# Feed-forwards of a two-block network: the tokens' high and low parts pass side by side in one matmul of 512 columns

### What is the reference?

```python
def swiglu(h, w_gate, w_up, w_down):
    return (jax.nn.silu(h @ w_gate) * (h @ w_up)) @ w_down
...
    for l in range(DEPTH):
        h = rms_norm(x, ffn1_norm[l])
        x = x + 0.5 * swiglu(h, ffn1_w_gate[l], ffn1_w_up[l], ffn1_w_down[l])
        ...
        h = rms_norm(x, ffn2_norm[l])
        x = x + 0.5 * swiglu(h, ffn2_w_gate[l], ffn2_w_up[l], ffn2_w_down[l])
```

### What was edited?

The tokens' high and low parts, XTh and XTl, become two halves of one tile XT of 512 columns per chunk. From unit 2 of each feed-forward on, gate and up have a bank of their own. The high part of the weights meets all 512 columns in one matmul, so that the bank's left half holds high with high and its right half high with low; the low part of the weights meets the high tokens and is added to the left half. ScalarE copies the right half to memory (PARTS), and VectorE adds it to the left one, for the gate and for the up product. Units 0 and 1 are as before.

```diff
@@ -146,11 +146,12 @@
         self.FH, self.FL = hid_r[:, 0:3, :], hid_r[:, 3:6, :]
         self.BIG = sb("BIG", [P, 32768], F32)
         self.H = sb("H", [P, 2, 1024], F32)
-        self.XTh = sb("XTh", [P, 8, 256], FR)
 
         with nc.sbuf_tensor("ROWS", [P, 4, 512], BF) as self.ROWS1:
             pass
-        self.XTl = sb("XTl", [P, 8, 256], FR)
+
+        self.XT = sb("XT", [P, 8, 512], FR)
+        self.XTh, self.XTl = self.XT[:, :, 0:256], self.XT[:, :, 256:512]
         self.RAW = sb("RAW", [P, NRAW, 1024], F32)
         self.WH = sb("WH", [P, NHALF, 512], FR)
         self.WL = sb("WL", [P, NHALF, 512], FR)
@@ -242,6 +243,12 @@
         if name not in self.landed:
             self.landed[name] = self.sem("ld_" + name)
         return self.landed[name], 16
+
+    def ffn_banks(self, f):
+
+        if f < 2:
+            return self.B[4 + f][:, 0:256], self.B[4 + f][:, 256:512]
+        return (self.B[6], self.B[7]) if f % 2 == 0 else (self.B[4], self.B[5])
 
     def views(self):
         pairs = lambda x, n: x.rearrange("p (c n) -> p c n", c=n)
@@ -309,7 +316,8 @@
 
         t = self.ffn = Tiles()
         ar = Arena(big, 30208)
-        t.GR, t.SG, t.HID = (pairs(ar(512), 2) for _ in range(3))
+        t.GR, t.SG, t.UP, t.HID = (pairs(ar(512), 2) for _ in range(4))
+        t.PARTS = pairs(big[:, 28800:29824], 4)
 
         t = self.mix = Tiles()
         ar = Arena(big, 4096)
@@ -502,6 +510,20 @@
                 self.mm(out, wh[:, w], c.XTh[:, cc, :], cc == 0, False)
                 self.mm(out, wh[:, w], c.XTl[:, cc, :], False, False)
                 t = self.mm(out, wl[:, w], c.XTh[:, cc, :], False, cc == 7)
+            t.then_inc(*c.used.mark(j))
+            self.pace.tick()
+
+    def wide_cols(self, key, ps):
+
+
+        c = self.c
+        for half in range(2):
+            j, wh, wl = self.half(key)
+            for a in range(4):
+                cc = half * 4 + a
+                w = slice(a * 128, a * 128 + 128)
+                self.mm(ps[:, :], wh[:, w], c.XT[:, cc, :], cc == 0, cc == 7, loose=True)
+                t = self.mm(ps[:, 0:256], wl[:, w], c.XTh[:, cc, :], False, cc == 7, loose=True)
             t.then_inc(*c.used.mark(j))
             self.pace.tick()
 
@@ -997,10 +1019,15 @@
         self.pace.fg.append(self.roots(stage))
         unit = lambda f: (("fd", layer, which, f), c.FH[:, f % 3, :], c.FL[:, f % 3, :])
         for f in range(22):
-            ps = self.bank(4 + f % 4)
-            self.cols(("fg", layer, which, f), ps[:, 0:256], stage if f == 0 else None)
-            self.cols(("fu", layer, which, f), ps[:, 256:512])
-            self.empty[4 + f % 4] = c.vec.at(stage, "hid", f)
+            if f < 2:
+                ps = self.bank(4 + f)
+                self.cols(("fg", layer, which, f), ps[:, 0:256], stage if f == 0 else None)
+                self.cols(("fu", layer, which, f), ps[:, 256:512])
+                self.empty[4 + f] = c.vec.at(stage, "hid", f)
+            else:
+                for b, key in zip((6, 7) if f % 2 == 0 else (4, 5), ("fg", "fu")):
+                    self.wide_cols((key, layer, which, f), self.bank(b))
+                    self.empty[b] = c.vec.at(stage, "hid", f)
             if f >= 2:
                 if f == 2:
                     for b in range(4):
@@ -1604,6 +1631,12 @@
 
         def hidden(f):
             r = f % 2
+            if f >= 2:
+                for k, ps in enumerate(c.ffn_banks(f)):
+                    e.wait_ge(*c.used.at(BASE[stage] + 4 * f + 2 * (f - 2) + 1 + 2 * k))
+                    if f >= 4:
+                        e.wait_ge(*c.vec.at(stage, "hid", f - 2))
+                    e.activation(t.PARTS[:, 2 * r + k, :], ps[:, 256:512], ACT.Copy).then_inc(*c.act.mark(stage, "parts", f, k))
             e.wait_ge(*c.vec.at(stage, "gr", f))
             if f >= 2:
                 e.wait_ge(*c.vec.at(stage, "hid", f - 2))
@@ -2383,17 +2416,28 @@
         self.pace.fg.append(self.roots(stage))
 
         def hidden(f):
-            r, ps = f % 2, c.B[4 + f % 4]
+            r = f % 2
+            gate, up = c.ffn_banks(f)
             if f >= 2:
                 e.wait_ge(*c.act.at(stage, "sg", f - 2))
             if f == 0:
                 e.wait_ge(*c.vec.at(stage, "rb"))
             e.wait_ge(*c.used.at(ups[f]))
-            e.tensor_tensor(t.GR[:, r, :], ps[:, 0:256], c.RB, ALU.mult).then_inc(*c.vec.mark(stage, "gr", f))
+            if f < 2:
+                e.tensor_tensor(t.GR[:, r, :], gate, c.RB, ALU.mult).then_inc(*c.vec.mark(stage, "gr", f))
+            else:
+                e.wait_ge(*c.act.at(stage, "parts", f, 0))
+                e.tensor_tensor(t.GR[:, r, :], gate[:, 0:256], t.PARTS[:, 2 * r, :], ALU.add).then_inc(*c.vec.mark())
+                self.own()
+                e.tensor_tensor(t.GR[:, r, :], t.GR[:, r, :], c.RB, ALU.mult).then_inc(*c.vec.mark(stage, "gr", f))
+                e.wait_ge(*c.act.at(stage, "parts", f, 1))
+                e.tensor_tensor(t.UP[:, r, :], up[:, 0:256], t.PARTS[:, 2 * r + 1, :], ALU.add).then_inc(*c.vec.mark("up", stage, f))
+                up = t.UP[:, r, :]
+                self.own()
             if f >= 2:
                 e.wait_ge(*c.xtl.at(stage, "g", f - 2))
             e.wait_ge(*c.act.at(stage, "sg", f))
-            e.tensor_tensor(t.HID[:, r, :], t.SG[:, r, :], ps[:, 256:512], ALU.mult).then_inc(*c.vec.mark(stage, "hid", f))
+            e.tensor_tensor(t.HID[:, r, :], t.SG[:, r, :], up, ALU.mult).then_inc(*c.vec.mark(stage, "hid", f))
             e.wait_ge(*c.xth.at(stage, "g", f))
             e.tensor_tensor(c.FL[:, f % 3, :], t.HID[:, r, :], c.FH[:, f % 3, :].bitcast(F32), ALU.subtract).then_inc(*c.xtl.mark(stage, "g", f))
```

### What does the profiler show before the change?

How to read it: one execution, slowest core, us unless ns; L and a number is a source line. 1 busy time by engine, 2 the same in 40 slices (tenths; PEclk the granted TensorE clock), 3 DMA queues, 4 the chain that set the end, 5 groups by cost and what they waited for, 6 DMA issues and landing times.

```text
span 3102.0 us, 56451 instructions
## 1 busy us (share of the span) xinstructions
PE 2999.0 (97%) x21828; PEld 2709.4 (87%) x21828; DVE 2126.4 (69%) x4542; ACT 1614.1 (52%) x3131; POOL 468.2 (15%) x363
## 2 busy tenths in 40 slices
PE   8989999999999989999999999899989999998999
PEld 8789999988887879999998888799768999976898
DVE  4559978799755556988879955655766565576655
ACT  5455544454555555554444455555535555564554
POOL 1212200000021112220000012123101222310122
PEclk9999999999999999999999999999989999998999
DMA  5345554444554434554444455365414556541354
GB/s 214 122 149 177 185 171 163 160 168 163 196 191 163 140 109 164 180 187 159 160 166 165 163 204 196 138 228 185 143 55 150 184 180 219 185 151 65 131 185 156
DMA packets 138651, 509.54 MB, mean 164 GB/s; under 512 B 15617, under 2 KB 16146, under 8 KB 137106
## 3 DMA queue, kind: packets, MB, share of 16 engines
q1 hardware_dynamic: 134352, 489.22, 45.8%
q10 hardware_dynamic: 4034, 16.72, 1.5%
HBM read 504.83 MB, written 1.05 MB: 163 GB/s over the span
## 4 chain that ended last, share of the span: by engine, by line
PE 88%; DVE 7%; ACT 3%; issue 1%; DMA 0%; POOL 0%; ACTq 0%; DVEq 0%; SPq 0%
PE ps L468 87%; PE ps L472 1%; ACT WH L1145 1%; DVE WL L1746 1%; ACT BIG L1280 1%; DVE BIG L1978 1%; DVE XTl L1818 0%; DVE BIG L1787 0%; DVE BIG L1973 0%; DVE BIG L2499 0%; DVE BIG L1835 0%; DMA BIG<-in_memT 0%; DVE BIG L2435 0%; DVE H L1912 0%; DVE BIG L1843 0%
## 5 line engine op out<-in xcount | busy, mean ns | idle before, releaser
L1145 ACT ACTIVATE WH<-RAW 128x512 fp32r<-128x512 f32 x1866 | 1158.2, 630 | 1078.5 <-PE ps L468 1065.6
L1746 DVE TENSOR_TENSOR WL<-RAW,WH 128x512 fp32r<-128x512 f32 x1537 | 1102.1, 724 | 718.1 <-ACT WH L1145 707.4
L468 PE MATMUL ps<-XTh,WH 128*128 128x256 f32 x3928 | 1126.3, 287 | 20.3 <-DVE XTl L1795 8.7
L468 PE MATMUL ps<-XTl,WH 128*128 128x256 f32 x3928 | 1116.3, 284 | 0.0
L468 PE MATMUL ps<-XTh,WL 128*128 128x256 f32 x3928 | 1115.8, 284 | 0.0
L2561 POOL TENSOR_TENSOR WL<-RAW,WH 128x512 fp32r<-128x512 f32 x329 | 439.3, 1335 | 2606.2 <-ACT WH L1145 2606.2
L468 PEld LDWEIGHTS ps<-XTh,WH 128*128 128x128 f32 x3928 | 757.5, 193 | 29.0 <-issue 9.9
L468 PEld LDWEIGHTS ps<-XTl,WH 128*128 128x128 f32 x3928 | 758.1, 193 | 3.0
L468 PEld LDWEIGHTS ps<-XTh,WL 128*128 128x128 f32 x3928 | 757.6, 193 | 0.0
L468 PE MATMUL ps<-WH,GH 128*128 128x512 f32 x1056 | 419.9, 398 | 6.9 <-DVE BIG L1995 2.4
L468 PE MATMUL ps<-WL,GH 128*128 128x512 f32 x1056 | 413.0, 391 | 0.0
(11 more groups left out here) (197 smaller groups left out, 2594.4 us busy)
## 6 DMA issues: line engine op xcount, KB each, us to landing
RAW<-in_w SPq DMA_DIRECT2D x933, 512.0 KB, 3.3
BIG<-in_ln ACTq DMA_DIRECT2D x4, 1024.0 KB, 7.0
BIG<-in_sk ACTq DMA_DIRECT2D x2, 1024.0 KB, 4.9
BIG<-in_na_bias ACTq DMA_DIRECT2D x2, 1024.0 KB, 5.1
BIG<-in_qk_gain ACTq DMA_DIRECT2D x2, 960.0 KB, 5.8
BIG<-in_memT ACTq DMA_DIRECT2D x4, 256.0 KB, 7.7
BIG<-in_xT ACTq DMA_DIRECT2D x1, 1024.0 KB, 5.3
H<-in_x ACTq DMA_DIRECT2D x1, 1024.0 KB, 8.1
```

The costliest lines, as they stand in the source:

```text
L468: return self.e.matmul(out, lhsT, rhs, start=start, stop=stop, skip_group_check=loose)
L1145: e.activation(wh, raw, ACT.Copy).then_inc(*c.hi.mark(j))
L1746: e.tensor_tensor(wl, raw, wh.bitcast(F32), ALU.subtract).then_inc(*c.lo_v.mark(j))
```

### How fast was the old version?

| | |
|---|---|
| time before, median of 3 (lowest to highest) | 3105.7 us (3104.99 to 3108.06) |
| the profiled execution: its time, its span | 3103.97 us, 3102.0 us |
| granted TensorE clock over the span | 0.985 |
| PE busy, PE weight load busy | 2999.0 us (97%), 2709.4 us (87%) |
| VectorE (DVE), ScalarE (ACT), GpSimd (POOL) busy | 2126.4, 1614.1, 468.2 us |
| chain that ended last, share of PE | 88% |
| high part of a weight half, ScalarE, mean | 630 ns |
| low part of a weight half, VectorE, GpSimd, mean | 724 ns, 1335 ns |

### What was predicted before the run?

The prediction took TensorE to set the time in the feed-forwards. From 3105.7 us it took 17.3 for the joined pairs and added 1.6 for the stage ends, giving 3090 us, range 3085 to 3099.

### What happened to the run time?

| | median, us | lowest to highest | executions |
|---|---|---|---|
| kernel before | 3105.09 | 3103.54 to 3108.06 | 10 |
| kernel after | 3098.32 | 3096.21 to 3101.79 | 10 |

A forecast was written before the change was run, and what follows sets the result against it.

The forecast's parts named there:

- The bound: In the feed-forwards TensorE sets the time, busy for the whole steady stretch at a granted clock of 1.00.
- The gain per joined pair: Gate and up, changed units: joining two 256-column matmuls saves 0.013 us, 0.360 to 0.347 us per chunk, 17 us in 1280.
- The prediction's own warning: Matmuls after a switch of width run slightly wider in places; part of the 13 ns may not return, gain nearer 10 us.
- the clean sum: Whole kernel: 3105.7 - 17.3 + 1.6 = 3090 us, with the full 13 ns saved per pair.
- The added work: Copies and adds lengthen the chain after up by some 0.6 us, hidden except at four stage ends, 0.4 us each, 1.6 us.
- The way to a slower time: Copies and adds queue behind weight splits, weight halves over 0.22 us late; at 0.4 in 80 units about 3120 us; slower 0.05.

### Why was the prediction wrong?

**The bound.** The prediction held that TensorE sets the time in the feed-forwards. That is true before and after: it is busy for all of the 126 us from 2032 to 2158 at a granted clock of 1.00. When gate and up passed 512 columns in every matmul, a unit took 9.97 us and the kernel 3222 us.

**The gain per joined pair; this step failed.** The prediction took 0.120 us for a matmul of 256 columns and 0.227 for one of 512 from stretches where each stands among its like, called the 0.013 us by which two short ones exceed a long one a fixed cost per matmul, and added: 0.347 us per chunk. (Its 17.3 us in 1280 chunks is 17.1 by these spacings.) Measured is a unit of 8.387 us instead of 8.50, so 0.113 us for 16 chunks, 0.007 saved per chunk and not 0.013, 9.0 us in 80 units.

The main cause of the missing gain is that the spacings don't add when long and short matmuls alternate. A unit takes 8.387 us where its 28 long and 16 short matmuls would make 8.267; that 0.12 us in 80 units is 9.6 us. The kernel before had 0.02 us of it per unit, 1.6 us in all, and the other 8 are what is missing from the 17. With the short matmuls made long as well, a unit took 9.97 us, exactly 44 x 0.2267, and nothing was missing. It is not the joined tile (read at 0.2266 us per matmul there), not the place in the bank (8.39 us with the short one adding to the other half), and not the added copies and adds (8.50 us, as before, with these in and the joining alone undone).

**What the mixture costs is not a price per change of width.** With four long and then four short matmuls the changes fell to a quarter, but the unit only to 8.354 us, and the time to 3097.2 us, 1.1 us less with overlapping ranges. Counted by runs of short matmuls, the excess over the uniform spacings is 0.02 us for one run of 48 (the kernel before), 0.087 for four runs of 4, 0.120 for sixteen of 1, none without any: about 0.02 us for a run of four or more and 0.008 for a single one. It appears in the long matmuls behind the run, 0.2325 us apart instead of 0.2267 for the first four or five of them, but for nine in the down product behind the fours. So the rule is fitted to these traces and is not exact. With all eight long matmuls of a unit ahead of the eight short ones, up waited for weights; what is left of a unit without the wait is an estimated 8.29 to 8.31 us, which agrees with the rule (8.31) and not with a price on every long matmul near a short one (8.38). What in TensorE does it, the weight loads or the queue ahead of it, was not isolated and stays open.

**The prediction's own warning.** It named the slightly wider spacing after a switch and 10 us as the gain in that case, but kept the clean sum as the likeliest. The size of that spacing could be read in the trace of the kernel before:

```profile
2098.81 0.40 PE L468 MATMUL ps<-WH,HIDR 128*128 128x512 f32 x1
...
2099.74 0.39 PE L468 MATMUL ps<-WL,HIDR 128*128 128x512 f32 x1
...
2100.65 0.62 PE L468 MATMUL ps<-WH,HIDR 128*128 128x512 f32 x2
...
2101.55 0.28 PE L468 MATMUL ps<-XTh,WH 128*128 128x256 f32 x1
```

The down product's first four long matmuls take 2099.74 - 2098.81 = 0.93 us, its last four 2101.55 - 2100.65 = 0.90. Before, a long matmul follows a short one once in a unit; in the changed kernel nearly every long matmul of gate and up does.

**The added work.** Two copies on ScalarE and two adds on VectorE per unit were to stay hidden except at the ends, 0.4 us in each feed-forward. In the steady stretch they did. The chain from up to the hidden low part grew by 0.49 us (0.6 forecast; the copies take 0.32 us each, where 0.43 was assumed), and the end costs 0.46 us. Left out was the start, where the first weight halves run late: the second unit's period grew by 0.24 us although its joined matmuls should have made it 0.11 shorter. Together 0.8 us per feed-forward, 3.3 in all, against 1.6. The feed-forwards of the changed kernel are thus 9.0 - 3.3 = 5.7 us shorter; the rest of the 6.8 lies outside them, within what executions of one kernel differ by. With the joining undone and the added work left in, the kernel took 3109.25 us, 4.1 above before, of which the feed-forwards' part is 2.6.

**The way to a slower time** did not come about: no unit of the steady stretch waits for a weight half. The margin was worked out as about 0.9 us, from a chain that ends near 6 us behind up and a need at 6.9. In the changed kernel's trace these are 5.8 and 7.0 us, a margin of 1.2:

```profile
2098.62 0.40 PE L476 MATMUL ps<-WH,HIDR 128*128 128x512 f32 x1
...
2103.09 1.29 POOL L2605 TENSOR_TENSOR WL<-RAW,WH 128x512 fp32r<-128x512 f32 x1 [5.98 <-ACT WH L1172]
...
2105.59 0.40 PE L476 MATMUL ps<-XT,WH 128*128 128x512 f32 x1
```

The first row is up's end, the second ends with the low part of the next up's second half at 2104.38, and the third is the first matmul that uses it. When all eight long matmuls of a unit stood ahead of the eight short ones, both halves were taken at the unit's start, 1.4 us earlier: every unit lost 0.49 to 0.54 us, and the kernel took 3138.7 us.

The Trainium skill, in "TensorE: Matmul & The Clock Gate", section "Back-to-back issue gap", gives N / 2.4 + 2.5 ns as the gap of an isolated matmul at the upper clock, and says that in a stream of weight loads and matmuls the spacing is set by both. By the formula a joined pair would save 2.5 ns, an estimate of 3.2 us for 1280 chunks. This stream doesn't follow the formula: 0.120 and 0.2267 us are both 13.3 ns above N / 2.4, and a joined pair saved 7 ns. That both operations set the spacing is compatible with spacings that depend on the neighbours, but no run here separates the two.

### What carries over to other kernels?

A spacing read where like stands among like is the price of a matmul in such a stretch, not a constant that can be added up in another mixture. Where a gain is a few per cent of each instruction, look for the new sequence somewhere in the old trace, here at the seam between gate or up and down, and price the gain by that.

Moving an addition from PSUM accumulation to other engines is free in the steady stretch as long as their chain fits under the operands in hand; count its cost at the beginning and the end of each stage. An order of matmuls that needs a weight half 1.4 us earlier made the kernel 33 us slower than the one before, where all of the excess was worth under 10.

### What did the runs show of the hardware that was not expected?

Matmuls of fp32r operands with a fresh weight load each stand 0.120 us apart at 256 columns and 0.2267 us at 512 in long uniform stretches, both 13.3 ns above the columns at 2.4 GHz. Behind short matmuls the first four or five long ones, in one case nine, stand 0.2325 us apart, while the matmul behind a single short one, or behind the first of several, starts 0.11 to 0.12 us after it. Behind a wait for weights the number of wide ones differs from unit to unit with the same matmuls in front.

The weight loads' lengths give no warning of it: they average 189 ns in the changed kernel's first feed-forward and 191 ns in the one before.
